# Hybrid decoder layer on eight cores: weight order, weight casts on POOL, and a new order of the first two rounds

**Profiler page.** The page is one execution under the profiler, slowest core; times in us unless marked ns, Lnnn a source line. Parts: engine busy times, 40 slices in busy tenths (PEclk is TensorE's granted clock), DMA queues, the critical chain, the costliest instruction groups (busy, mean ns, idle before and its releaser), DMA issues.

```text
span 408.0 us, 9013 instructions; the slowest of 8 cores (401.8 to 408.0 us)
## 1 busy us (share of the span) xinstructions
PE 337.6 (83%) x2800; PEld 240.8 (59%) x2824; DVE 261.8 (64%) x631; ACT 268.1 (66%) x524; POOL 210.0 (51%) x183
## 2 busy tenths in 40 slices
PE   0189978488989889988999899999999999986580
PEld 0177865156765767576747674777568748753430
DVE  0348313577856787678767865879478857847850
ACT  2449686747881889279937794587749857684222
POOL 2220070433558148823882378518974893574454
PEclk9998789798999999999999899999999999999586
DMA  7999999964451644514352424301350320130322
GB/s 196 313 247 318 277 239 275 278 214 138 133 164 63 203 145 125 194 65 118 118 168 117 116 93 135 151 0 55 103 208 2 105 104 2 51 106 2 129 78 103
DMA packets 36913, 57.61 MB, mean 141 GB/s; under 512 B 2946, under 2 KB 20226, under 8 KB 36868
## 3 DMA queue, kind: packets, MB, share of 16 engines
q1 hardware_dynamic: 36868, 57.05, 45.1%
HBM read 43.15 MB, written 13.89 MB: 140 GB/s over the span
## 4 chain that ended last, share of the span: by engine, by line
PE 44%; DVE 16%; ACT 13%; issue 13%; DMA 6%; POOL 5%; SPq 1%; POOLq 1%; DVEq 1%; ACTq 0%
PE bank L308 18%; PE bank L453 9%; PE bank L330 9%; DVE bb L781 3%; DMA sza<-w_in 2%; DVE vrs L825 2%; ACT mixT L680 2%; DVE mixT L945 1%; DMA mixT<-w_out 1%; DVE xres L955 1%; SPq L1126 1%; DVE t L929 1%; POOL rso L1076 1%; DVE stat L812 1%; ACT Tt L544 1%
## 5 line engine op out<-in xcount | busy, mean ns | idle before, releaser
L308 PE MATMUL bank<-hT,w_in_sb 128*128 128x256 bf16 x1280 | 155.7, 280 | 4.6 <-DVE hT L760 1.2
L308 PEld LDWEIGHTS bank<-hT,w_in_sb 128*128 128x128 bf16 x1280 | 126.7, 101 | 25.7 <-issue 6.2
L330 PE MATMUL bank<-w_in_sb,hT 128*128 128x512 bf16 x264 | 63.5, 386 | 8.2 <-DVE w_in_sb L742 5.2
L453 PE MATMUL bank<-w_out_sb,mixT 128*128 128x512 bf16 x256 | 60.6, 385 | 4.9 <-DVE mixT L945 1.8
L1076 POOL TENSOR_TENSOR rso<-rso,mhalf 128x4 f32<-128x4 f32 x17 | 20.8, 1225 | 64.6 <-DVE rso L909 64.6
L330 PEld LDWEIGHTS bank<-w_in_sb,hT 128*128 128x128 bf16 x272 | 26.3, 99 | 40.0 <-issue 11.4
L1091 POOL TENSOR_TENSOR xres<-xres,gf_bc 128x1024 f32<-128x1024 f32 x17 | 45.9, 2702 | 4.7 <-ACT xres L687 4.7
L453 PEld LDWEIGHTS bank<-w_out_sb,mixT 128*128 128x128 bf16 x272 | 26.3, 99 | 33.1 <-issue 5.7
L635 ACT ACTIVATE vhat<-gv,vrs 128x512 bf16<-128x512 f32 x16 | 13.0, 812 | 34.5 <-DVE vrs L825 34.5
L955 DVE TENSOR_TENSOR xres<-bank,xres 128x512 f32<-128x512 f32 x34 | 23.3, 686 | 13.7 <-PE bank L453 13.5
L1110 POOL TENSOR_TENSOR mixT<-t,gu 128x512 bf16<-128x512 bf16 x16 | 18.7, 1168 | 23.7 <-DVE t L929 23.5
(11 more groups left out here) (156 smaller groups left out, 670.0 us busy)
## 6 DMA issues: line engine op xcount, KB each, us to landing
xin<-xp SPq DMA_DIRECT2D x16, 512.0 KB, 6.8
xres<-xp SPq DMA_DIRECT2D x16, 512.0 KB, 4.7
yp<-xres SPq DMA_DIRECT2D x16, 512.0 KB, 3.1
xres<-w_in SPq DMA_DIRECT2D x20, 256.0 KB, 9.1
s0buf<-s SPq DMA_DIRECT2D x16, 256.0 KB, 3.6
ss_o<-s0buf SPq DMA_DIRECT2D x16, 256.0 KB, 3.3
mixT<-w_in SPq DMA_DIRECT2D x8, 256.0 KB, 9.9
s0buf<-w_in SPq DMA_DIRECT2D x5, 256.0 KB, 11.2
```

What stands on the lines that cost most here:

```text
L308: mm = e.matmul(banks[bk][:, bl * 256:(bl + 1) * 256], w_in_sb[:, c, col:col + 128], hT[r % 2][:, c, :], start=(c == 0), stop=(c == 7))
L330: mm = e.matmul(banks[bk][:], src[:, c, :], w_in_sb[:, c, 512 * g:512 * g + 512], start=(c == 0), stop=(c == 7))
L453: mm = e.matmul(banks[bk][:], mixT[yo(i) % 2][:, c, :], w_out_sb[:, c, 512 * hf:512 * hf + 512], start=(c == 0), stop=(c == 7))
```

**Timings so far.**

- time, median of 3 (range): 409.42 us (409.14 to 409.58)
- profiled execution, its own time: 410.8 us
- its span, slowest core: 408.0 us (cores 401.8 to 408.0)
- busy PE / DVE / ACT / POOL: 337.6 / 261.8 / 268.1 / 210.0 us
- share of the span PE / DVE / ACT / POOL: 83 / 64 / 66 / 51 %
- granted TensorE clock, mean of the core: 0.944
- moved by DMA: 57.6 MB, mean 141 GB/s

**Reference program.**

```python
h = _rms_norm(x, norm_g)
proj = jnp.einsum('bld,de->ble', h, w_in)            # 1024 -> 3584: q f i z_a u v z_b, 512 each
qf = silu(q); forget = lb + (1 - lb) * sigmoid(f); logf = log(forget); k = 1 - forget
o_a, s_new = _hgrn2_chunked(qf, logf, k, i, s0)       # S_t = diag(f_t) S_{t-1} + k_t v_t^T, o_t = S_t^T q_t
o_a = _rms_norm(o_a, hgrn_norm_g) * silu(z_a)
v_n = _layer_norm(gelu(v), sgu_ln_g, sgu_ln_b)
o_b = gelu(u) * _chunk_spatial_mix(v_n, w_s, b_s) * silu(z_b)   # causal 128x128 per head
out = x + jnp.einsum('ble,ed->bld', concat([o_a, o_b]), w_out)
y = _rms_norm(out, final_norm_g)
```

**Change tried.** The groups of weights come in another order (I second, after Q; ZB last), ScalarE's half of the casts goes to POOL, the ring is 9 slots instead of 12 and uses no tile of round 1, and the sample's transposed input moves to the two t1 buffers, so that tiles 2 and 3 can be transposed at once. The lists of all engines are written anew, those of the first two rounds above all: round 1's F, Q, I and ZA come before round 0's V, U and ZB. The lists of the loop and of the end change in places too. The final gain's broadcast is loaded after the last cast, since its tile now is two slots; the next input tiles and the sample's state are asked for at other places.

```diff
-W_ORDER = [G_F, G_Q, G_ZA, G_ZB, G_U, G_V, G_I]
+W_ORDER = [G_F, G_Q, G_I, G_ZA, G_V, G_U, G_ZB]
+        hTS = [t1[k][:].rearrange("p (c t) -> p c t", c=4) for k in range(2)]
+        vrow = {SI: oT_sb, NTILE_P - 1: gv[xo(NTILE_P - 1) % 2]}
-        wst = [xres[0][:, 0:512], xres[0][:, 512:1024], xres[1][:, 0:512], xres[1][:, 512:1024],
-               s0buf[2][:],
-               f32view(Qt[1], "p h t -> p (h t)"), f32view(Kt[1], "p h t -> p (h t)"), f32view(Kh[1], "p h t -> p (h t)"),
-               f32view(sza[1], "p h t -> p (h t)"), f32view(gu[1], "p h t -> p (h t)"),
-               f32view(mixT[0], "p c t -> p (c t)"), f32view(mixT[1], "p c t -> p (c t)")]
+        wst = [xres[0][:, 0:512], xres[0][:, 512:1024], xres[1][:, 0:512], xres[1][:, 512:1024], s0buf[2][:],
+               gf_bc[:, 0:512], gf_bc[:, 512:1024], f32view(mixT[0], "p c t -> p (c t)"), f32view(mixT[1], "p c t -> p (c t)")]
...
# TensorE
-            xT(0), xT(1), xT(SI), F(0, 0), F(0, 1), FS(), Q(0, 0), QS(), prepare(), ZA(0, 0), Q(0, 1), ZA(0, 1), ZAS(), ZBS(), ZB(0, 0), ZB(0, 1)
-            US(), U(0, 0), scores_sample(), U(0, 1), V(0), V(1), V(SI), I(0), xT(2), scores(0), I(1), I(SI), xT(3), F(1, 0), F(1, 1), scores(1)
-            o_u(0), state(1, 0), ZA(1, 0), mix(0), Q(1, 0), Q(1, 1), state(1, 1), onT(0), o_u(1), mix(1), ZA(1, 1), ZB(1, 0), out(0, 0), out(0, 1)
-            ZB(1, 1), onT(1), state(1, 2), xT(4), U(1, 0), U(1, 1), state(1, 3), out(1, 0), V(2), out(1, 1), V(3), xT(5), I(2), I(3)
+            xT(0), xT(1), F(0, 0), F(0, 1), xT(SI), FS(), Q(0, 0), Q(0, 1), QS(), xT(2), I(0), I(1), I(SI), xT(3), F(1, 0), F(1, 1), ZA(0, 0)
+            ZA(0, 1), prepare(), ZAS(), scores(0), Q(1, 0), scores(1), Q(1, 1), o_u(0), V(0), V(1), V(SI), I(2), scores_sample(), o_u(1), I(3)
+            U(0, 0), U(0, 1), US(), ZB(0, 0), ZA(1, 0), ZA(1, 1), ZB(0, 1), mix(0), ZBS(), U(1, 0), V(2), mix(1), U(1, 1), ZB(1, 0), onT(0)
+            ZB(1, 1), V(3), onT(1), state(1, 0), out(0, 0), xT(4), out(0, 1), state(1, 1), state(1, 2), xT(5), out(1, 0), out(1, 1), state(1, 3)
...
# POOL
+            def cast(gi, k2):
+                for c in (4 * k2, 4 * k2 + 2):
+                    k = 8 * gi + c
+                    w.wait_ge(d_w[k % NSLOT], 16 * (k // NSLOT + 1))
...
+                        e.tensor_scalar(w_in_sb[:, c, 512 * g:512 * g + 512], wst[k % NSLOT], ngc[:, c:c + 1], 1.0, ALU.mult, ALU.mult).then_inc(g_cast, 1)
...
+                        e.tensor_copy(w_out_sb[:, c, 512 * hf:512 * hf + 512], wst[k % NSLOT]).then_inc(g_cast, 1)
-            ones(), xnn(0), xnn(1), xnn(SI), zeros(), gKS(), gQS(), gQ(0), gKhS(), gK(0), vpow(0), vpow(1), vpow(SI), xnn(2), gKh(0), xnn(3)
-            rpow(0), gP(0), PmS(), mixB(0), xnn(4), rpow(1), mixB(1), gK(1), gQ(1), fpow(0), xnn(5), gKh(1), vpow(2), yg(0), vpow(3), gP(1)
+            ones(), xnn(0), xnn(1), cast(0, 0), cast(0, 1), zeros(), xnn(SI), cast(1, 0), cast(1, 1), xnn(2), cast(2, 0), cast(2, 1), xnn(3)
+            cast(3, 0), gK(0), cast(3, 1), gKS(), gQ(0), cast(4, 0), cast(4, 1), gKh(0), xnn(4), gQS(), cast(5, 0), gKhS(), cast(5, 1), cast(6, 0)
+            gK(1), rpow(0), cast(6, 1), gKh(1), vpow(0), vpow(1), vpow(SI), gQ(1), rpow(1), cast(7, 0), cast(7, 1), cast(8, 0), cast(8, 1), gP(0)
+            mixB(0), PmS(), vpow(2), vpow(3), mixB(1), xnn(5), gP(1), fpow(0), yg(0)
...
# SyncE (DMA issue)
-            xl(0), idb_in(), par_in(), xl(1), weights(0), xl(SI), weights(1), reset_in(), prep_in(), weights(2), weights(3), weights(4), xl(2)
-            const_in(), weights(5), weights(6), xl(3), weights(7), weights(8), s0l(0), s0l(1), xl(4), s0l(2), s0x(1, 0), xr(0), s0x(1, 1), vst(SI)
-            xl(5), xr(1), s0x(1, 2), st(0), s0x(1, 3)
+            xl(0), xl(1), idb_in(), par_in(), weights(0), prep_in(), reset_in(), xl(SI), weights(1), xl(2), xl(3), weights(2), weights(3), xl(4)
+            const_in(), weights(4), xl(5), weights(5), weights(6), weights(7), weights(8), gain_in(), xr(0), s0l(0), vst(SI), s0l(1), xr(1), s0l(2)
+            s0x(1, 0), s0x(1, 1), s0x(1, 2), s0x(1, 3), st(0)
```

More of the change, by code:

```diff
@@ L319, in feat_sample @@
                     for c in range(8):
-                        mm = e.matmul(banks[bk][:, hs(b)], w_in_sb[:, c, col:col + 128], hT[1][:, c, 0:128], start=(c == 0), stop=(c == 7))
+                        mm = e.matmul(banks[bk][:, hs(b)], w_in_sb[:, c, col:col + 128], hTS[c // 4][:, c % 4, :], start=(c == 0), stop=(c == 7))
                 mm.then_inc(full, 1)
@@ L327, in rows @@
                 weights_in(g)
-                src = hT[1][:, :, 0:128] if i == SI else hT[i // 2 % 2][:, :, 128 * (i % 2):128 * (i % 2) + 128]
                 for c in range(8):
-                    mm = e.matmul(banks[bk][:], src[:, c, :], w_in_sb[:, c, 512 * g:512 * g + 512], start=(c == 0), stop=(c == 7))
+                    src = hTS[c // 4][:, c % 4, :] if i == SI else hT[i // 2 % 2][:, c, 128 * (i % 2):128 * (i % 2) + 128]
+                    mm = e.matmul(banks[bk][:], src, w_in_sb[:, c, 512 * g:512 * g + 512], start=(c == 0), stop=(c == 7))
                 mm.then_inc(full, 1)
@@ L415, in o_turn @@
                 w.wait_ge(a_oq, 16)
-                w.wait_ge(d_const, 64)
+                w.wait_ge(d_const, 48)
                 for h in range(4):
@@ L507, in scalar @@
             w = Waits(e)
[L509 to L520, removed]
             def xsq(i):
@@ L697, in bounds @@
                 e.activation(lncol[:, :, 1], lncol[:, :, 0], AF.Tanh, scale=0.5).then_inc(a_lb, 1)
[L699 to L704, removed]
+            xsq(0), bounds(), xsq(1), F(0, 0), F(0, 1), xsq(SI), ln(0), FS(), xsq(2), lnS(), Q(0, 0), Q(0, 1), QS(), xsq(3), exps(0), expsS()
+            xsq(4), F(1, 0), F(1, 1), ZA(0, 0), ln(1), ZA(0, 1), spatial_bias(), ZAS(), exps(1), Q(1, 0), osq(0), Q(1, 1), gvv(0), gvv(1), vh(0)
+            gvv(SI), osq(1), U(0, 0), vh(1), vh(SI), US(), U(0, 1), ZA(1, 0), ZA(1, 1), ZB(0, 0), ZB(0, 1), ZBS(), gvv(2), U(1, 0), U(1, 1)
+            ZB(1, 0), s0c(1, 0), ZB(1, 1), s0c(1, 1), oq(1, 0), gvv(3), xsq(5), vh(2), oq(1, 1), s0c(1, 2), oq(1, 2), vh(3), fsq(0), s0c(1, 3)
+            fsc(0), oq(1, 3)
             for r in range(2, NR - 1):
@@ L707, in scalar, with bound_logits, bounds @@
                 (n0, n1), s = following(r), SI if r == SQ else None
[L708 to L712, removed]
+                fsq(z), osq(s), F(r, 0), s0c(r, 0), F(r, 1), fsc(z), osq(a), oq(r, 0), s0c(r, 1), ln(r), ZA(r, 0), Q(r, 0), s0c(r, 2), fsq(s)
+                oq(r, 1), Q(r, 1), xsq(n0), osq(b), ZB(r, 0), s0c(r, 3), fsc(s), ZA(r, 1), exps(r), ZB(r, 1), oq(r, 2), U(r, 0), fsq(a), U(r, 1)
+                gvv(c), oq(r, 3), fsc(a), xsq(n1), gvv(d), vh(c), vh(d)
+            fsq(11), F(7, 0), F(7, 1), osq(12), fsc(11), ln(7), Q(7, 0), ZA(7, 0), Q(7, 1), osq(13), ZA(7, 1), exps(7), ZB(7, 0), ZB(7, 1), fsq(12)
+            gvv(14), U(7, 0), gvv(15), fsc(12), U(7, 1), vh(14), vh(15), fsq(13), osq(14), fsc(13), osq(15), fsq(14), fsc(14), fsq(15), fsc(15)
         def vector(e):
             w = Waits(e)
-            def bounds():
+            def bound_logits():
                 w.wait_ge(d_par, 16)
                 e.tensor_tensor(lncol[:, :, 0], lbl[:, 0, :], lbl[:, 1, :], ALU.subtract).then_inc(v_lb, 1)
+            def bounds():
                 w.wait_ge(a_lb, 1)
@@ L750, in xT @@
                 w.wait_ge(t_xT, xo(i) + 1)
[L751 to L756, removed]
+                if i in (4, 5):
                     for full in (t_F, t_Q, t_ZA, t_ZB, t_U):
                         w.wait_ge(full, 2)
-                o = hT[1][:, :, 0:128] if i == SI else hT[i // 2 % 2][:, :, 128 * (i % 2):128 * (i % 2) + 128]
-                e.tensor_copy(o, banks[bank_of[("xT", i)]][:].bitcast(BF16).rearrange("p (c t) -> p c t", c=8)).then_inc(v_hT, 1)
+                    w.wait_ge(t_I, 2)
+                pb = banks[bank_of[("xT", i)]][:].bitcast(BF16).rearrange("p (c t) -> p c t", c=8)
+                if i == SI:
+                    e.tensor_copy(hTS[0], pb[:, 0:4, :])
+                    e.tensor_copy(hTS[1], pb[:, 4:8, :]).then_inc(v_hT, 1)
+                else:
+                    e.tensor_copy(hT[i // 2 % 2][:, :, 128 * (i % 2):128 * (i % 2) + 128], pb).then_inc(v_hT, 1)
             def keys_of(T, o, done):
@@ L830, in vout @@
                 k = 1 if i == SI else 2
-                t = gv[xo(i) % 2]
+                t = vrow[i]
                 w.wait_ge(a_vout, k)
-                w.wait_ge(d_const, 64)
+                w.wait_ge(d_const, 48)
                 e.tensor_tensor(t[:], t[:], g_bc[:], ALU.mult).then_inc(v_vout, 1)
@@ L927, in t1f @@
                     w.wait_ge(g_mixB, y - 1)
+                else:
+                    for full in (t_FS, t_QS, t_ZAS, t_ZBS, t_US):
+                        w.wait_ge(full, 1)
+                    w.wait_ge(t_V, xo(SI) + 1)
+                    w.wait_ge(t_I, xo(SI) + 1)
                 for h in range(4):
@@ L964, in rf @@
```

(31 more changed lines are left out.)

79 lines of the change are left out of this document (29 added, 50 removed).

**After the run.** Run time went up by 2.4%.

The changed kernel takes 419.63 us (median of 4 executions, 418.84 to 431.0) against 409.33 us; the ratio is 1.0244, 95% interval [1.0226, 1.0262]. The kernel is slower by 10 us, where 10 us faster was forecast.

What follows compares the result with a forecast made beforehand. Pace was held to be set by the order in which TensorE and DMA meet, neither alone. 10 us idle recovered plus 2 us denser stretch minus 2 us ring slack: net 10, 399.4 us; predicted 399.5, range 391 to 408.

Steps and rivals of the forecast that it cites:

- Of 15 us idle, 10 are recovered: First projections to round 2: TensorE idles some 15 us; round 1's work fills loading gaps, recovering 10 us.
- A denser stretch gives 2 us back by the clock: Stretch up to round 2: denser TensorE work runs at full clock, gaining 2 us more.
- Nine slots and casts behind gates give back 2 us: Loading phase: 9-slot ring leaves less slack for late POOL or VectorE casts, two of POOL's behind gates; 2 us lost.
- POOL's casts take 560 ns, half of the time of a tile twice as wide: Weight casts: POOL gains 36 of about 560 ns, half of 1123 ns, some 20 us where it had room.
- ScalarE loses 26 us: Weight casts: ScalarE loses 36 of 717 ns, 26 us that were in its queue ahead of evictions.
- The reordered loop is neutral: Loop's new order of work: taken as neutral, with no gain or loss in the sum.
- The way named for the other side: Loop costs 2.5 us in each of five rounds, late casts stall nine slots; near 413 us, slower given 0.13.

Runs made afterwards that it cites:

- round 5's swaps: Changed kernel with VectorE's t1 of the sample tile ahead of the first Spb and POOL's gain multiplication behind both mixB, round 5 only: 418.24 us, ratio 1.0226.

**Why the prediction was wrong.**

The main cause of the outcome is in the order of two kinds of lists, and not in the matmuls or the bytes. (a) The new order of the rounds behind the loading phase costs time: the rounds from 2 to the end take 283.1 us instead of 276.0, 4.1 of the 7.1 us in the one round that holds the sample's tile. With these lists alone put back they took 277.6 us, and the kernel 415.3 us against 419.6 (ratio 1.0149 against 1.0244). (b) In the loading phase two small transfers, the sample's first state tiles and the store of the sample's rows, were issued only when the last cast was done, at 108 us, and TensorE stood waiting, 6.6 us on the slowest core. With both issued ahead the kernel took 415.4 us (ratio 1.0132). With both undone it took 410.0 us, ratio 1.0015 [0.9992, 1.0037], against the original: the 2.4% are accounted for. That the start brought no gain to set against them has a third reason, new idle time at 20 to 50 us, which no run took away.

- **Of 15 us idle, 10 are recovered.** This step failed. Filling the later gaps worked: in 50 to 110 us TensorE's idle time, mean of the cores, fell from 12.0 to 1.7 us. But from 20 to 50 us it rose from 2.0 to 9.6 us, which the forecast put at nothing, and in 110 to 125 us from 1.4 to 4.9. In all, between the first projection and round 2, TensorE was idle 14.1 us before and 16.8 us after. With the two transfers ahead it was 13.8 us, with the old loop besides 13.7: 0.4 us recovered, not 10. Round 2 then did start 3.2 and 4.0 us earlier than in the kernel before, but that much came with the earlier first projection (18.1 and 18.5 us against 22.1), since the sample's tile, transposed at 21.65 us on core 0 before the change, no longer stands ahead of it; the forecast had no term for this.
- **A denser stretch gives 2 us back by the clock.** Wrong by sign. After its idle stretches TensorE's granted clock fell to 0.66 and 0.68 in 30 to 50 us, and to 0.77 and 0.72 in 110 to 130 us; summed from the granted clock ahead of round 2, mean of the cores, 24.7 us were spent at the lower level against 17.9 before, and TensorE was busy 95.8 us with work that took 93.1. With the transfers ahead it was 19.6 us at the lower level, and with both repairs 16.6.
- **Nine slots and casts behind gates give back 2 us.** The direction was right and the size too small. From 34.9 to 42.0 us nothing was issued at all, since the next slot's cast stood on POOL behind a normalisation that waited 6.24 us for ScalarE; how much of the new idle time at 20 to 50 us that makes was not tried, nor was a ring of 12 slots. The last cast came 19 us later (108.3 against 89.5), but a late last cast alone cost little: with both transfers ahead it was still at 107 us, 4.6 us were won, and TensorE waited at most 1.14 us at a time from 100 to 130 us. What it costs is what is queued behind it in the one issue queue. Moving ahead only the state tiles brought 2.1 us at the start of round 2, since the second transfer then made a wait of 4.65 us in the first one's place.
- **POOL's casts take 560 ns, half of the time of a tile twice as wide.** They took 690 ns undisturbed and 751 to 892 on the mean of a group. VectorE's own went from 485 to 786 ns from the same tiles. To move them did not help: with POOL's casts put back on ScalarE, spread over its list in one way, the kernel took 429.4 us, 10 us more. That no placing on ScalarE would do better is not shown.
- **ScalarE loses 26 us.** It lost 14.3 us of busy time. The new order of its work needs 46 table loads instead of 41, 6.4 us more, and all five stand ahead of round 2.
- **The reordered loop is neutral.** This was the other failed step, and the larger one: 7.1 us, of which the lists put back gave 5.6, none of it looked for, since the forecast read only the stretch up to round 2. The two readable waits of round 5 (2.46 and 2.14 us, each behind a VectorE operation that POOL held up) fit the 4.1 us so well that they looked like the cause; with both removed the round still took 45.6 of 46.2 us, since a third wait grew from 1.12 to 3.21 us and the clock was at its lower level for 3.4 us or more beside it. That the lists as a whole carry the 4.1 us is shown (42.1 us with the old ones); which entry sets the round is open.
- The way named for the other side, a loop with 2.5 us more in each round and stalled slots, ending at 413 us, had both halves in kind. The loss was not spread over the rounds and the time was 6.6 us beyond it. It had been given a chance of 0.13.

Open: with both repairs the start is 4.0 us shorter and rounds 2 to 4 take 2.9 us longer than before the change, 3.3 of it in round 2. TensorE waits there for ScalarE, ScalarE for a state tile, and that tile for the queue (core 3; TensorE, ScalarE, issue queue):

```profile
153.25 1.91 PE L310 MATMUL bank<-hT,w_in_sb 128*128 128x256 bf16 x16 [2.47 <-ACT sza L557]
```

```profile
151.50 0.63 ACT L643 ACTIVATE s0b<-s0buf 128x512 bf16<-128x512 f32 x1 [5.32 <-DMA s0buf<-s]
```

```profile
138.19 0.39 SPq L1120 DMA_DIRECT2D ss_o<-s0buf  x1
147.19 0.38 SPq L1120 DMA_DIRECT2D s0buf<-s  x1
```

On every core ScalarE waits 4.1 to 6.4 us at this place, where the kernel before has at most 1.4. The tile is asked for only when its last store has landed, and for that store, issued 2 us behind three loads of 512 KB, the queue waited 8.5 us; in the kernel before the same three loads went 6.5 us ahead of it, and the tile was asked for 2.4 us behind the store. A third entry of the issue queue seems to be in the wrong place, then, but it was not moved.

**What to carry to other kernels.**

When a change moves the end of a loading phase, follow what stands in the issue queue behind its last gated entry, and ask of each transfer whether it needs that gate; here two that did not need it cost 4.6 us at the start of round 2, and moving one of them uncovered the other. When a change fills idle time in one stretch, ask what it takes away in the stretch ahead: here 10.3 us were filled in 50 to 110 us and 7.6 opened in 20 to 50. When lists are rewritten "besides", cost them with the same care as the part that is meant to gain: cutting the span at the first instruction of each round takes a minute and showed 4.1 of 8.5 us in one round. A wait that has the size of the loss is not yet its cause, since a second one may stand just behind it.

**What the runs showed of the hardware.**

- Some VectorE operations are held for the length of a POOL instruction that runs beside them: four kk went from 1.38 to 4.24 us, an Spb from 0.68 to 2.09, and in the run with round 5's swaps a scan from 2.28 to 4.38 us beside a POOL multiplication of 2.35 us and what followed it. Copies of a PSUM bank beside such multiplications kept their 0.68 us.
- POOL casts 128x512 from float32 to bfloat16 in 0.69 us undisturbed, ScalarE in 0.71, VectorE in 0.49.
- A table load of ScalarE takes 1.28 us, and how many there are depends on the order of its activations: 41 before and 46 after, and with the casts put back on ScalarE still 46.
- TensorE's clock stayed low beyond the idle time that went before it: behind the 6.6 us at 113 to 119.6 us the slowest core's clock was 0.72 in 120 to 130 us, with TensorE busy 9.27 of 10 us.
